# Four column quarters for past values and conditioning products, in alternating order

## The chip, the core and the metric

The kernel runs on one core of a Trainium2 chip. The metric is the device time of one execution in microseconds, from launch to the last write. It is compared as a median over several runs on the same chip, the kernel before beside the changed one. A profiled execution leaves a trace of each engine's instructions; all rows below are from it. TensorE is PE there (PEld its weight loads), VectorE is DVE, ScalarE ACT, GpSimd POOL, and SyncE SP.

## The reference, cut to what matters

One inference step of a one-layer decoder: a prompt of 1024 tokens and 8 sample sequences of 8 tokens each. Two parts of it are touched. The conditioning vectors (one of the prompt, eight of the samples: 9 rows) go through a product with a 1024 x 6144 matrix. And the sample sequences attend to 1024 past positions each, kept in pages of 128, with stick-breaking weights:

```python
mod = (jax.nn.silu(c) @ w_ada + b_ada)[:, None, :]
sh1, sc1, g1, sh2, sc2, g2 = jnp.split(mod, 6, axis=-1)
h = rms_norm(x, norm1_w) * (1 + sc1) + sh1
...
z = jnp.einsum('bqhd,bkhd->bhqk', q, k) * (SB_HEAD_DIM ** -0.5) + sb_bias
log_keep = jnp.where(mask, jax.nn.log_sigmoid(-z), 0.0)
after = lax.cumsum(log_keep, axis=3, reverse=True) - log_keep
w = jnp.where(mask, jnp.exp(jax.nn.log_sigmoid(z) + after), 0.0)
return jnp.einsum('bhqk,bkhd->bqhd', w, v)
```

After attention come a chunked scan (Mamba-2 SSD, 8 chunks of 128 prompt tokens and the samples), a merge of the two branches and a mixture of 16384 single-neuron experts, which takes the larger part of the time and is not touched.

## The kernel before

The program is a row of phases with a barrier of all engines between them: `ada_phase` (first third of the conditioning, first norm), `project_phase`, `attend_phase`, `ssd_phase` (the scan, and beside it the other two thirds of the conditioning), `merge_phase`, and then the experts. Within a phase each engine has its own program; the order of the work is written out by hand, and semaphores tie the engines together. TensorE takes its instructions as they are written.

**Conditioning.** The product is computed with the 9 conditioning rows as the weights that TensorE holds (128 x 9, eight chunks of the 1024 inputs) and the matrix as the moving data. `ada_phase` does 16 of the 48 blocks of 128 outputs, in four groups of four: for each group, eight accumulating matmuls of 512 columns (L578). Two groups stand ahead of the norm's sums of squares (`Norm.tensor`, L298) in TensorE's order, two behind them. VectorE copies each group's 9 rows out of the accumulators (L598); then 16 transposes (L591) turn them to 128 x 9 blocks, and VectorE adds the bias (L609) and goes on to the modulated norm, which ends the phase. SyncE loads the weights in the order: small inputs, groups 0 and 1, the two halves of x, groups 2 and 3, and the first weights of the next phase.

`ssd_phase` does the other 32 blocks, four in each chunk of the scan. `part_of_mod` (L1837) stands at the end of a chunk's work on TensorE, in two halves of 256 columns with eight matmuls each (L1844). After it come the next chunk's transposes (`transposed`, L1785), which wait for VectorE's update of the state (L2048), then `both` (L1795, L1796), `spread_out` (L1808) and the results of the chunk (L1823, L1824): each head has two matmuls, and even heads write columns 0 to 63 of the array, odd heads 64 to 127. VectorE's `keep_rows` copies the 9 rows of a chunk (L2028). After the last chunk 32 transposes turn them (L1876), VectorE adds the bias (L2065), and the sample sequences follow.

**Past values.** `attend_phase` walks over 4 pairs of heads (i), each pair with two heads (u) of 12 steps. A step on TensorE is: scores of the step after next (L1341), the two sums of this step (L1350, L1355), values of the last step (L1367), and then a piece of the samples' work if the step is its slot: scores of past keys in steps 0 to 3, their turning at 7, their sums at 15, and past values in steps 18 to 21 (one step later in the first iteration), two sequences in each. For a sequence, `past_values` adds eight products, one a page (L1305: 16 rows of weights, which are 2 heads x 8 tokens, against 128 keys x 128 columns), and one product with the new tokens (L1307). Even sequences stand at rows 0 to 15 of the accumulator, odd ones at 64 to 79. ScalarE copies the results out (`keep_values`, L1569), four transposes turn them (L1316), and ScalarE takes them (`take_past`, L1579). GpSimd loads the pages of values in two halves of four sequences (L1216). VectorE, beside the attention of the prompt, sweeps rows of the expert matrix for their largest value (L390).

Of the kernel before, what the change touches and what calls it, by code (L numbers as in the profile page):

```python
# [31 lines left out]
P = 128  # L32
# [4 lines left out]
LS = 8  # L37
# [54 lines left out]

C_ONE, C_NEG, C_NTRI, C_TRI, C_STRICT, C_ID, C_IOTA, C_BTRI, C_BSTRICT, C_SEQ, C_PAIR, C_SIDE = (
# [237 lines left out]

def modulated(dve, link, s, src, dst, shift, scaled, between=None):
# [190 lines left out]
def ada_phase(nc, a, s, sem):  # L523
# [7 lines left out]
    with ExitStack() as ctx:  # L531
        ring = ctx.enter_context(nc.sbuf_tensor("ada_ring", [P, MOD_FIRST, KC, P], F32))
        cond = ctx.enter_context(nc.sbuf_tensor("cond", [P, KC, N], F32))
        rows = ctx.enter_context(nc.sbuf_tensor("mod_rows", [N, MOD_FIRST, P], F32))
        cond_act = s["cond_act"]
        mod_ps = ctx.enter_context(nc.psum_tensor("mod_ps", [N, GROUPS, 512], F32))
# [5 lines left out]
        cond_ready = sem("cond_ready")  # L542
# [5 lines left out]
        with nc.Block() as block:  # L548
# [25 lines left out]
            def _(pe):  # L574
                def rows_of(g):
                    pe.wait_ge(ada_in[g], 16 * GROUP)
                    for k in range(KC):
                        mm = pe.matmul(mod_ps[:, g, :], cond_act[:, k, :], ring[:, g * GROUP:(g + 1) * GROUP, k, :],  # L578
                                       start=(k == 0), stop=(k == KC - 1))
                    mm.then_inc(mod_summed, 1)  # L580

                pe.wait_ge(small_in, 48)
                pe.wait_ge(cond_ready, 1)
# [6 lines left out]
                for c in range(MOD_FIRST):  # L590
                    mm = pe.transpose(turn_ps[:, c, :], rows[:, c, :], s["const"][0:N, C_ID:C_ID + N])  # L591
# [470 lines left out]
def attend_phase(nc, a, s, sem):  # L1062
# [4 lines left out]
    with ExitStack() as ctx:  # L1067
        def sb(name, shape):
# [32 lines left out]
            "p (x d) -> p x d", d=P)  # L1101
# [57 lines left out]
        with nc.Block() as block:  # L1159
# [79 lines left out]
            def _(pe):  # L1239
# [52 lines left out]
                def past_values(i, qs):  # L1292
                    if qs[0] == 0:
# [5 lines left out]
                    for q in qs:  # L1299
                        if q % (NSEQ // 2) == 0:  # L1300
                            pe.wait_ge(v_in[q * 2 // NSEQ], (i + 1) * (16 * NSEQ // 2 * NPAGE))
                        side = q % 2 * HD
                        res = op[side:side + ROWS, q // 2 * P:(q // 2 + 1) * P]
                        for j in range(NPAGE):
                            pe.matmul(res, w_s[:, j, q * ROWS:(q + 1) * ROWS], vp[:, q, j, :],  # L1305
# [2577 lines left out]
```

## Time and profile before

| what | us |
| --- | --- |
| median of 3 runs | 4362.17 (4357.04 to 4362.85) |
| the profiled execution | 4365.0 |
| its span, first to last instruction | 4363.3 |
| TensorE busy | 4139.6 (95%) |
| VectorE busy | 3215.7 (74%) |
| `ada_phase` | 0 to 71 |
| `attend_phase` | 717 to 1229, TensorE busy 465.9 |
| `ssd_phase` | 1229 to 1476, TensorE busy 215.7 |

Busy shares are of the whole span, and what a phase is bound by has to be read in the phase. A row of the timeline gives the start, the length from the first start to the last end, the engine, the line, the tiles and the count of instructions; in brackets stands the idle time of the engine ahead of it and what ended it. Matmuls are pipelined, so the length of a row holds the tail of its last one, and the next row may start before it ends. A row of windows gives the busy time of each engine with its count, then the granted clock of TensorE as a share of 2.4 GHz.

### The profile page before, as it was taken

To read this page: it belongs to the slowest core of one execution; us is meant where nothing else is said; L and a number is where in the kernel's file an instruction comes from. 1 tells how busy PE (TensorE), PEld (TensorE's weight loads), DVE (VectorE), ACT (ScalarE), POOL (GpSimd) and SP (SyncE) were. 2 spreads that over 40 slices of the span, in tenths; PEclk is the share of its full clock that TensorE was granted. 3 is DMA by queue.
4 is the path that set the end of the run, shared out by engine and by line. 5 is a ranking of instruction groups with operands and counts; after the bars stand their busy time and mean duration, and the time that the engine had idled before them with its cause. 6 is when DMAs were issued, how large, how long until landed. Compare 5 with 4: busy or idle time off the path is not lost. (4 is left out here: it accounts for less than half of the span.)

```text
span 4363.3 us, 68120 instructions
## 1 busy us (share of the span) xinstructions
PE 4139.6 (95%) x24791; PEld 2445.3 (56%) x24791; DVE 3215.7 (74%) x5703; ACT 1476.9 (34%) x2008; POOL 991.6 (23%) x1026
## 2 busy tenths in 40 slices
PE   6999898999988899799999999999999999999998
PEld 2666664444455476576556555656655555555554
DVE  4346444466678676666889988989968888888887
ACT  3333342333421333422334444444442222222222
POOL 0000112323300011000232223222213333333331
PEclk8999998999999699899999999999999999999999
DMA  5762775556445499744587778677779888888883
GB/s 222 245 213 102 250 266 183 162 173 184 140 131 159 177 334 333 259 153 139 202 287 268 290 258 312 252 275 280 275 268 338 299 294 288 299 302 294 285 301 126
DMA packets 425331, 1049.64 MB, mean 241 GB/s; under 512 B 38819, under 2 KB 209443, under 8 KB 416483
## 3 DMA queue, kind: packets, MB, share of 16 engines
q0 software_dynamic: 113472, 398.52, 27.5%
q1 hardware_dynamic: 251842, 402.99, 26.7%
q10 hardware_dynamic: 59744, 244.74, 14.9%
q8 instruction: 142, 2.33, 0.2%
q14 instruction: 131, 1.07, 0.1%
HBM read 819.85 MB, written 226.27 MB: 240 GB/s over the span
## 5 line engine op out<-in xcount | busy, mean ns | idle before, releaser
L503 PE MATMUL dot_ps<-h_parts,u_parts 128*128 128x416 f16 x6144 | 1110.8, 339 | 5.0 <-ACT gelu L3001 5.0
L503 PEld LDWEIGHTS dot_ps<-h_parts,u_parts 128*128 128x128 f16 x6144 | 593.3, 98 | 456.7 <-issue 6.2
L503 PE MATMUL totals_ps<-act_parts,v_parts 128*128 128x416 f16 x3072 | 548.0, 341 | 7.8 <-DVE h L3670 5.4
L516 PE MATMUL in_ps<-h_parts_in,in_parts 128*128 128x384 f16 (+1 forms) x3168 | 514.4, 319 | 4.5 <-DVE in_parts L919 4.5
L503 PE MATMUL totals_ps<-onehot_space,u_parts 128*128 128x416 f16 x2304 | 448.4, 340 | 5.7 <-DVEq L3757 5.7
L503 PEld LDWEIGHTS totals_ps<-act_parts,v_parts 128*128 128x128 f16 x3072 | 301.8, 98 | 250.4 <-issue 7.8
L3779 POOL DMA_INDIRECT rows_in<-in_v,row_space x204 | 299.6, 1469 | 508.6 <-DVE h L3679 495.8
L516 PEld LDWEIGHTS in_ps<-h_parts_in,in_parts 128*128 128x128 f16 x3168 | 310.5, 98 | 170.5 <-DVE in_parts L919 4.6
L2899 POOL DMA_INDIRECT u_rows_in<-tmp_u_rows,row_space x192 | 254.8, 1327 | 565.7 <-DVE row_dot L3263 535.5
L3001 ACT ACTIVATE gelu<-dot_ps,units 128x416 f32<-128x416 f32 x256 | 155.5, 607 | 614.8 <-PE dot_ps L503 601.8
L503 PEld LDWEIGHTS totals_ps<-onehot_space,u_parts 128*128 128x128 f16 x2304 | 225.8, 98 | 186.5 <-DVEq L3756 6.0
L3670 DVE SCALAR_TENSOR_TENSOR h<-totals_ps,sum_unit,h 128x416 f32<-128x416 f32 x372 | 237.7, 647 | 115.3 <-PE totals_ps L503 114.8
L3679 DVE SCALAR_TENSOR_TENSOR h<-rows_in,row_space,h 128x1024 f32<-128x1024 f32 x204 | 260.2, 1275 | 1.4
L3263 DVE CUSTOM_DVE_ANT_1 u_rows_in<-u_rows_in,h_parts 128x1024 f32<-128x1024 f32 x192 | 229.6, 1217 | 36.3 <-DMA u_rows_in<-tmp_u_rows,row_space 36.2
L3026 ACT ACTIVATE h<-w_ps 128x512 f32<-128x512 f32 x208 | 215.5, 1069 | 5.2 <-PE w_ps L2926 4.7
L3254 DVE SCALAR_TENSOR_TENSOR u_parts<-u_chunks,units,u_parts 128x1024 f16<-128x1024 f32 x126 | 161.6, 1283 | 71.7 <-ACT u_parts L2992 71.5
L3579 ACT ACTIVATE v_parts<-v_group,units 128x1024 f16<-128x1024 f32 x64 | 68.3, 1137 | 393.4 <-PE totals_ps L503 370.1
L1216 POOL DMA_DIRECT2D vp<-in_cache_v x256 | 137.4, 537 | 181.0 <-issue 181.0
L503 PE MATMUL totals_ps<-onehot_space,cand_space 128*128 128x416 f16 x768 | 177.1, 339 | 0.0
L3579 ACT ACTIVATE u_parts<-u_chunks,units 128x1024 f16<-128x1024 f32 x45 | 48.4, 1139 | 355.7 <-PE totals_ps L503 355.7
L503 PE MATMUL query_ps<-h_parts,onehot_space 128*128 128x384 f16 (+1 forms) x1080 | 168.5, 317 | 0.0
L372 POOL DMA_DIRECT2D merge_sweep<-in_u x64 | 34.0, 531 | 559.6 <-DMA x_again<-tmp_o 293.6
(476 smaller groups left out, 6395.2 us busy)
## 6 DMA issues: line engine op xcount, KB each, us to landing
u_chunks<-in_u SPq DMA_DIRECT2D x128, 512.0 KB, 6.5
tmp_g<-gelu ACTq DMA_DIRECT2D x128, 416.0 KB, 5.5
tmp_w<-h ACTq DMA_DIRECT2D x26, 2048.0 KB, 8.7
onehot_space<-tmp_g SPq DMA_DIRECT2D x32, 1664.0 KB, 7.4
attend_v_sweep<-in_v ACTq DMA_DIRECT2D x80, 512.0 KB, 3.9
tmp_u_rows<-proj_rows ACTq DMA_DIRECT2D x64, 512.0 KB, 5.3
merge_sweep<-in_u POOLq DMA_DIRECT2D x64, 512.0 KB, 7.0
tmp_u_rows<-merge_rows ACTq DMA_DIRECT2D x64, 512.0 KB, 6.3
```

What stands on the lines that cost most here:

```text
L503: mm = pe.matmul(bank, left(x), right(y), start=first and x == 0 and y == 0, stop=last and x == 1)
L516: mm = pe.matmul(bank(q), left(x), right(y, t0, n), start=first is not None and x == 0 and y == 0, stop=last is not None and x == 1)
L1216: pool.dma_start(vp[:, q, j, :], src).then_inc(v_in[part], 16)
L2899: pool.indirect_dma_start(row[n % RR], None, a["u_rows"].rearrange("n p d -> (n p) d"), bass.IndirectOffsetOnAxis(s["row_u"][:, n:n + 1], ...
L3001: act.activation(gl[:, r, t0:t0 + n], ps[:, q, 0:n], ACT.Gelu_apprx_tanh, scale=units[:, DOT_UNIT:DOT_UNIT + 1]).then_inc(gelu_done, 1)
L3026: act.activation(w_stage[:, r, :, k:k + 4].rearrange("p e t -> p t e"), w_ps[:, n % 4, :].rearrange("p (t e) -> p t e", e=NK), ACT.Copy, s ...
L3254: dve.scalar_tensor_tensor(u16[:, 1, r, :, :], u[:, r, :, :], units[:, U_SCALE:U_SCALE + 1], u16[:, 0, r, :, :], ALU.mult, ALU.subtract).t ...
L3263: dve.tensor_tensor_reduce(x.rearrange("p (k d) -> p k d", d=P), x.rearrange("p (k d) -> p k d", d=P), h_tok[n // FULL], 1.0, 0.0, ALU.mul ...
L3579: act.activation(v_part(r, 0, j), v[r][:, j, :], ACT.Copy, scale=units[:, V_SCALE:V_SCALE + 1]).then_inc(v_hi, 1)
L3670: ins = dve.scalar_tensor_tensor(x, ps[:, bank(at), 0:n], sum_unit[:, :], x, ALU.mult, ALU.add)
L3679: dve.scalar_tensor_tensor(to, x, s["row_coef"][:, n:n + 1], to, ALU.mult, ALU.add).then_inc(row_added, 1)
L3779: pool.indirect_dma_start(row[n % RR], None, a["v"].rearrange("g p j d -> (g p j) d"), bass.IndirectOffsetOnAxis(s["row_v"][:, n:n + 1], a ...
```

## The change

Past values: the eight sequences are taken in two sets of four. Sequence 4x + side of set x writes rows 32 side to 32 side + 15 of the accumulator, that is quarter `side` of TensorE's columns, and the products alternate over the four quarters. A slot now holds half the pages (part 0 or 1) of four sequences rather than all pages of two; the new tokens' products stand behind the second half. ScalarE copies four pieces of 256 columns rather than two of 512, and two transposes turn them rather than four.

Conditioning: the 9 rows of weights are widened to 32 with zeros (`widened`, on VectorE, once in each phase: a reduction, a memset and a copy). Input chunk k writes quarter k mod 4, so that four partial sums of two chunks each stand in the four quarters. VectorE copies 128 rows rather than 9, and in place of a transpose a matmul with a 0/1 matrix (`fold`, 128 x 9) adds the four quarters and turns them. In the scan, eight matmuls of 512 columns replace 16 of 256.

```diff
+COLS_G = 32
...
+def widened(dve, link, s, wide, fold):
+    same = s["const"][:, C_ID:C_ID + P].rearrange("p (j q) -> p q j", q=COLS_G)[:, 0:1 + NSEQ, :]
+    link.mark(dve.tensor_reduce(fold[:, :], same, AX.X, ALU.add))
+    link.link(dve.memset(wide[:, :, :], 0.0))
+    return dve.tensor_copy(wide[:, :, 0:1 + NSEQ], s["cond_act"][:, :, :])
...
                     for k in range(KC):
-                        mm = pe.matmul(mod_ps[:, g, :], cond_act[:, k, :], ring[:, g * GROUP:(g + 1) * GROUP, k, :],
-                                       start=(k == 0), stop=(k == KC - 1))
+                        rows_k = slice(k % 4 * COLS_G, (k % 4 + 1) * COLS_G)
+                        mm = pe.matmul(mod_ps[rows_k, g, :], wide[:, k, :],
+                                       ring[:, g * GROUP:(g + 1) * GROUP, k, :], start=(k < 4), stop=(k >= 4),
+                                       skip_group_check=True)
...
-                pe.wait_ge(cond_ready, 1)
+                pe.wait_ge(widened_, 1)
...
                 for c in range(MOD_FIRST):
-                    mm = pe.transpose(turn_ps[:, c, :], rows[:, c, :], s["const"][0:N, C_ID:C_ID + N])
+                    mm = pe.matmul(turn_ps[:, c, :], rows[:, c // GROUP, c % GROUP, :], fold[:, :], start=True, stop=True)
...
-                    dve.tensor_copy(rows[:, g * GROUP:(g + 1) * GROUP, :].rearrange("q c m -> q (c m)"),
-                                    mod_ps[:, g, :]).then_inc(rows_ready, 1)
+                    dve.tensor_copy(rows[:, g, :, :].rearrange("q c m -> q (c m)"), mod_ps[:, g, :]).then_inc(rows_ready, 1)
...
+                dve.wait_ge(small_in, 48)
+                dve.wait_ge(cond_ready, 1)
+                widened(dve, link, s, wide, fold).then_inc(widened_, 1)
...
+                    def res(side):
+                        return op[side * 32:side * 32 + ROWS, x * P:(x + 1) * P]
+
+                    for j in range(part * NPAGE // 2, (part + 1) * NPAGE // 2):
+                        for side in range(4):
+                            q = x * 4 + side
+                            pe.matmul(res(side), w_s[:, j, q * ROWS:(q + 1) * ROWS], vp[:, q, j, :],
+                                      start=(j == 0 and x == 0), stop=False, skip_group_check=True)
+                    if part == 1:
+                        for side in range(4):
+                            q = x * 4 + side
+                            mm = pe.matmul(res(side), new_rows[:, i, q * ROWS:(q + 1) * ROWS],
+                                           s["v_tok"][0:TS, TILES, i * P:(i + 1) * P],
+                                           start=False, stop=True, skip_group_check=True)
+                        mm.then_inc(op_done, 1)
...
-                    for x in range(NSEQ // 2):
+                    for x in range(NSEQ // 4):
                         mm = pe.transpose(op[:, x * P:(x + 1) * P], o_rows[:, x, :], const[:, C_ID:C_ID + P])
...
-                        past_values(i, (2 * (x - at["values"]), 2 * (x - at["values"]) + 1))
+                        past_values(i, (x - at["values"]) // 2, (x - at["values"]) % 2)
...
-                    for e in range(2):
-                        rows = slice(e * HD, e * HD + ROWS)
-                        ins = act.copy(o_rows[rows, :, :], op[rows, :].rearrange("p (x d) -> p x d", d=P))
+                    for e in range(4):
+                        rows = slice(e * 32, e * 32 + ROWS)
+                        ins = act.copy(o_rows[rows, :, :],
+                                       op[rows, 0:NSEQ // 4 * P].rearrange("p (x d) -> p x d", d=P))
...
+                def part_of_mod(c):
+                    pe.wait_ge(ada_in, c * 16 + 16)
+                    pe.wait_ge(mod_kept, c + 1)
                     for k in range(KC):
-                        mm = pe.matmul(mod_ps[:, own.start * P:own.stop * P], s["cond_act"][:, k, :], ring[:, own, k, :],
-                                       start=(k == 0), stop=(k == KC - 1), skip_group_check=True)
+                        rows_k = slice(k % 4 * COLS_G, (k % 4 + 1) * COLS_G)
+                        mm = pe.matmul(mod_ps[rows_k, :], wide[:, k, :], ring[:, :, k, :],
+                                       start=(k < 4), stop=(k >= 4), skip_group_check=True)
+                    mm.then_inc(mod_summed, 1)
...
                 for c in range(NMOD - MOD_FIRST):
-                    mm = pe.transpose(turned[:, c, :], mod_rows[:, c, :],
-                                      const[0:1 + NSEQ, C_ID:C_ID + 1 + NSEQ])
+                    mm = pe.matmul(turned[:, c, :], mod_rows[:, c, :], fold[:, :], start=True, stop=True,
+                                   skip_group_check=True)
...
-                dve.sem_inc(mod_kept, 1)
+                widened(dve, link, s, wide, fold).then_inc(mod_kept, 1)
```

How the instructions stand on TensorE in the second iteration of attention, from the sums of one value step to the first product of the next but one. `op_ps` is the accumulator of past values, `vp` the pages, `z_ps` and `o_ps` belong to the prompt's attention; a row gives the line, the tiles and the count. Before:

```order
L1367 MATMUL o_ps<-wgt,v 64x256
L1305 MATMUL op_ps<-vp,z_rows 16x128 x8
L1307 MATMUL op_ps<-v_tok,z_new 16x128
L1305 MATMUL op_ps<-vp,z_rows 16x128 x8
L1307 MATMUL op_ps<-v_tok,z_new 16x128
L1341 MATMUL z_ps<-q,k 128x512
L1350 MATMUL z_ps<-soft,const 128x512
L1355 MATMUL z_ps<-later,const 128x384
L1367 MATMUL o_ps<-wgt,v 64x384
L1305 MATMUL op_ps<-vp,z_rows 16x128 x8
```

After (line numbers are those of the changed kernel, some 14 to 21 higher):

```order
L1386 MATMUL o_ps<-wgt,v 64x256
L1322 MATMUL op_ps<-vp,z_rows 16x128 x16
L1360 MATMUL z_ps<-q,k 128x512
L1369 MATMUL z_ps<-soft,const 128x512
L1374 MATMUL z_ps<-later,const 128x384
L1386 MATMUL o_ps<-wgt,v 64x384
L1322 MATMUL op_ps<-vp,z_rows 16x128 x16
L1327 MATMUL op_ps<-v_tok,z_new 16x128 x4
L1360 MATMUL z_ps<-q,k 128x512
```

The 16 products of the pages that one step issues are the same number; they were two runs of eight, each with its new tokens' product behind it, and are now one run of 16 over four quarters, with four new tokens' products in every second step.

The second place is TensorE at the end of the scan's last chunk. `y_ps` takes the results and then the turned conditioning, `acs_ps` the conditioning products, `xt_ps` the state. Before:

```order
L1823 MATMUL y_ps<-seg,xdt 64x128
L1824 MATMUL y_ps<-grow,st 64x128
L1833 MATMUL xt_ps<-xend,btok 128x512 x2
L1844 MATMUL acs_ps<-ada_rest,cond_act 9x256 x16
L1876 MATMUL y_ps<-const,h 128x9 x32
L1785 MATMUL xt_ps<-const,xc 64x128 x8
```

After:

```order
L1844 MATMUL y_ps<-seg,xdt 64x128
L1845 MATMUL y_ps<-grow,st 64x128
L1854 MATMUL xt_ps<-xend,btok 128x512 x2
L1863 MATMUL acs_ps<-ada_rest,cond_wide_ssd 32x512 x8
L1893 MATMUL y_ps<-fold_ssd,h 128x9 x32
L1806 MATMUL xt_ps<-const,xc 64x128 x8
```

Eight matmuls of 512 columns stand where 16 of 256 stood, and the 32 transposes of 9 rows are 32 products over 128 rows.

## Rows read from the trace of the kernel before

**Rows 1.** Groups by form: line, engine, tiles, count | busy us, mean ns.

```profile
L1305 PE MATMUL op_ps<-vp,z_rows 128*16 128x128 f32 x512 | 61.5, 273 | 0.0
```

**Rows 2.** Busy time in two windows: PE, PEld, DVE, ACT, POOL, clock, DMA.

```profile
897.00:912.00 15.00, 14.41 (x39) 5.19 (x38) 14.56 (x23) 7.65 (x13) 6.44 (x12) 1.00 0.80 251
945.00:976.00 31.00, 31.00 (x176) 17.18 (x176) 17.50 (x27) 8.71 (x15) 0.62 (x1) 1.00 0.44 126
```

**Rows 3.** Timeline of TensorE in attention, second iteration: start, length, what, count.

```profile
946.95 1.92 PE L1305 MATMUL op_ps<-vp,z_rows 128*16 128x128 f32 x16
948.80 0.39 PE L1307 MATMUL op_ps<-v_tok,z_new 64*16 64x128 f32 x2
949.12 1.92 PE L1305 MATMUL op_ps<-vp,z_rows 128*16 128x128 f32 x16
...
951.29 1.12 PE L1341 MATMUL z_ps<-q,k 64*128 64x512 f32 x2
```

**Rows 4.** Timeline of the first phase, ScalarE and TensorE, in order of time.

```profile
21.86 4.11 ACT L268 ACTIVATE h<-x 128x1088 f32<-128x1088 f32 x4 [15.19 <-DMA x<-in_x]
26.91 14.89 PE L298 MATMUL sum_ps<-h,const 128*128 128x384 f32 x48
27.29 4.11 ACT L268 ACTIVATE h<-x 128x1088 f32<-128x1088 f32 x4 [1.31 <-DMA x<-in_x]
...
41.74 13.90 PE L578 MATMUL mod_ps<-ada_ring,cond_act 128*9 128x512 f32 x32
56.41 1.15 PE L591 MATMUL mod_turned<-const,mod_rows 9*128 9x9 f32 x16 [0.77 <-DVE mod_rows L598]
```

**Rows 5.** Timeline of TensorE in the scan, results of one chunk.

```profile
1308.51 0.39 PE L1824 MATMUL y_ps<-grow,st 128*64 128x128 f32 x4
1308.73 0.44 PE L1823 MATMUL y_ps<-seg,xdt 128*64 128x128 f32 x4
...
1310.87 2.16 PE L1808 MATMUL ab_ps<-const,dta 128*128 128x128 f32 x16 [0.61 <-DVE seg L1990]
```

**Rows 6.** Timeline of the scan, TensorE and VectorE around the conditioning products.

```profile
1297.76 7.07 PE L1844 MATMUL acs_ps<-ada_rest,cond_act 128*9 128x256 f32 x32
...
1303.03 1.22 DVE L2048 TENSOR_TENSOR st<-st,xt_ps 128x1024 f32<-128x1024 f32 x1
1304.77 1.09 PE L1785 MATMUL xt_ps<-const,xc 128*128 128x128 f32 x8
...
1316.83 7.08 PE L1844 MATMUL acs_ps<-ada_rest,cond_act 128*9 128x256 f32 x32
```

**Rows 7.** Waits of VectorE in the scan: us in total, times, longest.

```profile
DVE seg L1990 <- ACT grow L1933: 5.4, 6, 0.9
```

**Rows 8.** Timeline and issues of the first iteration's pages of values.

```profile
829.52 1.92 PE L1305 MATMUL op_ps<-vp,z_rows 128*16 128x128 f32 x16
831.32 0.54 POOL L1216 DMA_DIRECT2D vp<-in_cache_v  x1 [0.60 <-issue]
...
vp<-in_cache_v POOLq DMA_DIRECT2D x28, 64.0 KB, 3.5
```

**Rows 9.** Timeline of ScalarE at the end of an iteration of attention.

```profile
978.39 1.15 ACT L1569 COPY h<-op_ps 16x512 f32<-16x512 f32 x2
980.72 0.69 ACT L1630 ACTIVATE wgt<-z_ps,bias_a 128x512 f32<-128x512 f32 x1 [1.18 <-PE z_ps L1355]
```

**Rows 10.** Timeline of TensorE: small products with full fp32 weights.

```profile
658.52 1.85 PE L785 MATMUL dt_ps<-wdt,h 128*128 128x16 f32 x16
```

**Rows 11.** Timeline and window after a wait of TensorE in the scan.

```profile
1250.12 0.46 PE L1823 MATMUL y_ps<-seg,xdt 128*64 128x128 f32 x4 [4.62 <-DVE xend L2038]
1250.20:1253.20 3.00, 3.00 (x32) 3.00 (x32) 3.00 (x9) 0.00 (x0) 0.00 (x0) 0.54 0.02 5
```

**Rows 12.** Timeline of the scan's end, VectorE and TensorE.

```profile
1398.09 0.68 DVE L2028 COPY h<-acs_ps 9x512 f32<-9x512 f32 x1 [2.39 <-PE acs_ps L1844]
1398.83 2.33 PE L1876 MATMUL y_ps<-const,h 9*128 9x9 f32 x32 [0.77 <-DVE h L2028]
```

More of the change, by code:

```diff
@@ L533, in ada_phase @@
         cond = ctx.enter_context(nc.sbuf_tensor("cond", [P, KC, N], F32))
-        rows = ctx.enter_context(nc.sbuf_tensor("mod_rows", [N, MOD_FIRST, P], F32))
+        rows = ring[:, 0:MOD_FIRST:GROUP, 0:GROUP, :]
         cond_act = s["cond_act"]
-        mod_ps = ctx.enter_context(nc.psum_tensor("mod_ps", [N, GROUPS, 512], F32))
+        wide = ctx.enter_context(nc.sbuf_tensor("cond_wide", [P, KC, COLS_G], F32))
+        fold = ctx.enter_context(nc.sbuf_tensor("fold", [P, N], F32))
+        mod_ps = ctx.enter_context(nc.psum_tensor("mod_ps", [P, GROUPS, 512], F32))
         turn_ps = ctx.enter_context(nc.psum_tensor("mod_turned", [P, MOD_FIRST, N], F32))
@@ L1290, in past_sums, with past_values @@
                     mm.then_inc(sp_done, 1)
-                def past_values(i, qs):
-                    if qs[0] == 0:
+                def past_values(i, x, part):
+                    if x == 0 and part == 0:
                         pe.wait_ge(s_w_ready, i + 1)
@@ L1298, in past_values @@
                             pe.wait_ge(s_o_taken, i)
[L1299 to L1305, printed above, removed]
-                                      start=(j == 0), stop=False, skip_group_check=True)
-                        mm = pe.matmul(res, new_rows[:, i, q * ROWS:(q + 1) * ROWS],
-                                       s["v_tok"][0:TS, TILES, i * P:(i + 1) * P],
-                                       start=False, stop=True, skip_group_check=True)
-                        if q % (NSEQ // 2) == NSEQ // 2 - 1:
-                            mm.then_inc(op_done, 1)
+                    if part == 0:
+                        pe.wait_ge(v_in[x], (i + 1) * (16 * NSEQ // 2 * NPAGE))
+                    def res(side):
[12 more added lines that the diff above has]
+                        mm.then_inc(op_done, 1)
                 def turn_values(i):
                     pe.wait_ge(o_kept, i + 1)
-                    for x in range(NSEQ // 2):
+                    for x in range(NSEQ // 4):
                         mm = pe.transpose(op[:, x * P:(x + 1) * P], o_rows[:, x, :], const[:, C_ID:C_ID + P])
@@ L1574, in take_past @@
                     at = slice(i, i + 1) if isinstance(i, int) else bass.ds(i, 1)
-                    src = op[:, :].rearrange("p (x e r) -> p x e r", e=2, r=HD)
+                    src = op[:, 0:NSEQ // 4 * P].rearrange("p (x e r) -> p x e r", e=4, r=32)
                     for g in range(2):
                         rows = slice(g * HD, (g + 1) * HD)
-                        to = o_s[rows, at, :].rearrange("p o (x e l) -> p (o x) e l", e=2, l=LS)
+                        to = o_s[rows, at, :].rearrange("p o (x e l) -> p (o x) e l", e=4, l=LS)
                         ins = act.copy(to, src[rows, :, :, g * LS:(g + 1) * LS])
@@ L1717, in ssd_phase @@
         ring = sb("ada_rest", [P, RING, KC, P])
-        HALF_RING = RING // 2
-        mod_ps = acs_ps[0:1 + NSEQ, :]
-        mod_rows = s["h"][0:1 + NSEQ, :, :].rearrange("q k t -> q (k t)")[:, 0:(NMOD - MOD_FIRST) * P].rearrange(
+        wide = sb("cond_wide_ssd", [P, KC, COLS_G])
+        fold = sb("fold_ssd", [P, 1 + NSEQ])
+        mod_ps = acs_ps[:, :]
+        mod_rows = s["h"][:, :, :].rearrange("q k t -> q (k t)")[:, 0:(NMOD - MOD_FIRST) * P].rearrange(
             "q (c m) -> q c m", m=P)
@@ L1868, in _ @@
                     state(c)
-                    part_of_mod(c, 0)
-                    part_of_mod(c, 1)
+                    part_of_mod(c)
                 pe.wait_ge(mod_kept, TILES + 1)
```

11 lines of the change are left out of this document (2 added, 9 removed).

## The prediction

> **What bounds the kernel now.** I read the groups of instructions first, to see how much the touched matmuls weigh, then the busy windows and the timeline of TensorE around each of the three places that the change touches. The past-value products alone hold TensorE for 61.5 us [rows 1]. Every fp32 matmul of the program is two instructions on the engine (256 past-value products stand as x512).
>
> Attention: two windows of the same iteration, one without past values and one around them, must be read side by side. Without them 15.0 us hold 14.41 us of TensorE and 14.56 of VectorE; with them 31.0 us hold 31.00 of TensorE and 17.50 of VectorE [rows 2]. TensorE alone bounds the stretch with past values, and VectorE waits there. The timeline shows a block: 16 instructions in 1.85 us, then the two of the new rows, the same again for the next sequence, and the following product starts 4.34 us after the block's first (946.95 to 951.29) [rows 3]. There are 4 blocks in an iteration and 4 iterations: 16 x 4.34 = 69.4 us, all on the path.
>
> Conditioning, first part: TensorE works from 26.91 (sums of squares, 14.89 us) and 41.74 (products, 13.90 us) with hardly a gap, and the end of this chain, the turned rows at 56.41, lets VectorE go on [rows 4]. Second part (the scan over chunks): a chunk's products take 7.07 us of TensorE, a chunk is 19.07 us long (1297.76 to 1316.83) and VectorE works through it but for one wait of 0.9 us, for a ScalarE result whose own source TensorE could only start once VectorE had made room (its 0.61 us) [rows 5 to 7]. There VectorE is the bound.
>
> **The change, part by part.**
> *How fast do quarters run?* The trace has halves: in the scan, the results of even heads go to columns 0 to 63 and of odd heads to 64 to 127, and two heads' instructions run at once. Four instructions pass each 0.22 us (1308.51 to 1308.73), 55 ns each [rows 5], though the program issues all four of one head before the next head's. A product of the same 128 columns with one column group takes 1.75 us for 16, or 109 ns [rows 3] (1.85 less the 0.10 of the switch that follows). So the engine overlaps separate column groups fully at two, and looks far enough ahead in the program to find them. Four are not shown. The bounds are 27 ns (109/4) and 109 ns; the nearest row is 55 ns. I take 27 ns: at two groups the overlap was complete, each instruction read its own moving data, and nothing in those rows shows a limit that the third group would meet. The Trainium skill speaks of this in "TensorE: Matmul & The Clock Gate", Part 3 (packing small matmuls): three column groups gained 2.38 times there, that is 0.79 of the full factor. By that share four would gain 3.2 times, 34 ns, and the attention term below would be some 4 us smaller; no row here shows three or four.
>
> *Past values.* An even block becomes 32 instructions, 32 x 0.027 = 0.87, plus 0.10 for a switch: 0.97 us. An odd block adds 8 instructions of the new rows, with 0.10 for the switch to 64 rows: 1.29. The mean is 1.13, so 3.21 us less in each of 16 blocks, 51.4. But VectorE comes near: TensorE's 31.0 would be 31.0 - 12.8 = 18.2, VectorE has 17.5 in it. In the window without past values the length was 0.44 above the larger of the two; with 0.5 added, 18.7 instead of 31.0 [rows 2]: 12.3 x 4 = **-49.2 us**. The values must have landed: in the first iteration the last page is issued at 831.32 and lands 3.5 later, 834.8; it is wanted by the third block, which would start two steps of 4.7 us (18.7/4) after 829.52, at 838.9 [rows 8]. Covered, with 4 us to spare. ScalarE's four copies of 256 columns replace two of 512 (0.58 each); it sits idle 1.18 us before its next step [rows 9], so nothing, at worst 1.2 x 4.
>
> *Conditioning, first part.* VectorE's three new operations come before any weights are there: nothing. The first two groups of products end well before ScalarE's first square at 22.9 (21.86 + 1.03), so the sums can start there instead of 26.91; four rounds of 1.86 reach 30.3, then they wait for the last square at 31.4 (27.29 + 4.11), and 24 instructions of 0.31 end at 38.9 [rows 4]; I take 39.2, as the pause before 22.9 may leave a slow start. The weights of the last two groups: the second half of x came 5.43 us after the first for 2.18 MB, so 4.19 MB more land 10.5 us later, at 37.8; in time. Their 32 instructions took 13.90; at a quarter 3.5, to 42.7. Copy and wait as before 0.77, turning at 43.5. The turning is now 16 full products with 128 x 128 weights; the nearest row is 16 instructions with such weights and 16 columns in 1.85 us, 116 ns each [rows 10], so 32 take 3.7 and end at 47.2. Before: 56.41 + 1.15 = 57.56. **-10.4 us**, from -7 (two groups at once) to -11.5.
>
> *Conditioning, second part.* In the loop VectorE bounds, so 7.07 becoming 1.8 frees TensorE and no time. It costs some: TensorE would end the products at 1299.6 and wait for the state, 1303.03 + 1.22 [rows 6], 4.6 us. After such a gap of 4.62 us (before 1250.12) the granted clock was 0.54, the 1.2 GHz level, for the next 3.0 us [rows 11], about 1.4 to 1.5 us of work lost. TensorE has 0.5 us (1304.25 against 1304.77) and 0.61 us to give before VectorE notices: 0.4 a chunk, 7 chunks, **+2.8**, between 0 and the rival below. At the end, the last products now precede VectorE's copy, which loses its 2.39 us wait; but 64 instructions of 116 ns, 7.4 us, replace the 2.33 of 32 transposes [rows 12]: **+2.7**, and **+1.5** if they too start at the low clock. VectorE's three preparations come while it waits for TensorE anyway: nothing, at most 2.
>
> Sum: -49.2 - 10.4 + 2.8 + 2.7 + 1.5 = **-52.6 us**. The profiled execution took 4365.0 us (span 4363.3), 2.8 above the median of 4362.17. So 4365.0 - 52.6 = 4312.4 there, and 4309.6 as a median: 4310.
>
> **Rivals.**
> 1. *Only two run at once* (a limit that two groups don't reach). For: 55 ns is the fastest 128-column fp32 rate in these rows. Against: no sign of a limit in them. Blocks of 1.85 and 2.39, mean 2.12: 2.22 x 16 = 35.5 gained; first part 7.0; second part +6: -36.5, so 4326.
> 2. *No overlap, no penalty*: only blocks' switches fall away (about -4), the fuller turning adds 2.5 and 2.7: 4363, no change.
> 3. *Slower: each change of column group drains the array.* Place: every product, now alternating. Price: the 0.10 us of a switch in [rows 3], which there goes with a change from 128 to 64 rows. 288 products in attention, 64 and 32 in conditioning: 384 x 0.10 = 38 us, with no overlap left to pay for it, plus rival 2's +1: 4401. It decides from the point at which a drain exceeds the overlap it prevents; [rows 5] speak against it, where halves alternate at 55 ns.
> 4. *The clock takes the scan.* If the pauses left the low level in force for all of a chunk, TensorE's other 11.4 us of a chunk (19.07 - 7.07 - 0.61) would be 22.8, with the products at that level 26.3 against 19.1: 7.2 x 7 = 50, less the 2.8 counted: 4357, no change that can be told. For: the row with 0.54. Against: it lasted 3 us. The Trainium skill, "TensorE: Matmul & The Clock Gate", in the section on HAM oscillation, has this as a rule that speaks against the change: bursts of matmuls with waits between them are throttled again at each wait. By that rule every chunk starts slow; the row at 1250 agrees that it happens after a 4.62 us wait.
>
> **Numbers.** Forecast 0.64, rival 1 0.23, rival 2 0.04, rival 3 0.05, rival 4 0.04. The forecast's own range is 4299 (51.4 + 11.5 gained, only the fuller turning lost: 4302, and 3 for the spread of runs) to 4318 (41 ns, halfway from 27 to the nearest row). With rival 1 inside, 4299 to 4328 holds a bit over 8 in 10. About 0.2% (9 us) is what a measurement can tell from no change: faster 0.87 (forecast and rival 1), same 0.08 (rivals 2 and 4), slower 0.05 (rival 3).
>
> **What would show it.** Past-value instructions about 27 ns apart, blocks of 1.0 and 1.3 us, and a window of four value steps of 18 to 19 us instead of 30.7; the turned conditioning at 47, not 56.4; chunks of the scan still 19.1 to 19.5 apart, with a low clock at their start; 64 turning instructions in 7 to 9 us. The prediction fails if past-value instructions stay 55 or 109 ns apart, if VectorE or a page of values is waited for by TensorE in the value steps, or if the chunks grow by more than 1 us.

## The result and the profile after

The changed kernel takes 4330.06 us as a median of four runs (4326.98 to 4331.69), beside 4362.37 for the kernel before (4357.04 to 4362.85): a ratio of 0.9926, 95% interval 0.9914 to 0.9939. It is faster by 32 us, where 52.6 were forecast; the time lies 12 us above the forecast's own range (4299 to 4318) and 2 us above the one that takes in the first rival (to 4328). The profiled execution is the fastest of the four, 4326.98 us with a span of 4325.3, against 4365.0 and 4363.3 before. So 38.0 us of difference can be looked for in the two traces; the medians differ by 32.3, and the 6 us between the two figures are spread of the runs.

Where it went, by the first product of each phase on TensorE (for the scan the first of L1795, L1816 after, which comes 2.9 us behind the phase's first instruction there):

| stretch | before | after | forecast | measured |
| --- | --- | --- | --- | --- |
| start to the first product of `project_phase` | 83.4 | 74.3 | -10.4 | -9.1 |
| `project_phase` (not touched) | 635.1 | 633.5 | 0 | -1.5 |
| `attend_phase` | 517.5 | 474.1 | -49.2 | -43.3 |
| `ssd_phase` | 235.9 | 255.4 | +7.0 | +19.4 |
| merge and experts (not touched) | 2891.4 | 2888.0 | 0 | -3.4 |
| sum | 4363.3 | 4325.3 | -52.6 | -38.0 |

The last row but one says nothing on the change: over all eleven traces of this case that stretch lies between 2886.5 and 2892.1 us, and `project_phase` between 633.4 and 636.0.

The groups of TensorE by form answer to [rows 1] (line, engine, tiles, count | busy us, mean ns of one | idle before). Line numbers are those of the changed kernel:

```profile
L1322 PE MATMUL op_ps<-vp,z_rows 128*16 128x128 f32 x512 | 17.1, 274 | 0.0
L1863 PE MATMUL acs_ps<-ada_rest,cond_wide_ssd 128*32 128x512 f32 x128 | 15.4, 598 | 0.0
L1893 PE MATMUL y_ps<-fold_ssd,h 128*128 128x9 f32 x64 | 13.8, 362 | 3.5 <-DVE h L2045 3.5
```

The past-value products hold TensorE for 17.1 us instead of 61.5: four quarters do run at once. One instruction still takes 274 ns; only their starts lie closer. But the new turning in the scan, 64 small instructions, costs 13.8 us.

**Attention.** The window over four value steps that answers to the second of [rows 2] (the same 176 instructions of TensorE) and the stretch behind it, then the timeline of a block with its new tokens, which answers to [rows 3]:

```profile
924.82:943.14 18.32, 18.32 (x176) 7.97 (x176) 15.75 (x26) 8.72 (x15) 0.00 (x0) 1.00 0.63 187
950.00:1035.30 85.30, 78.80 (x195) 32.09 (x194) 57.18 (x120) 35.81 (x71) 35.36 (x66) 0.90 0.67 204
```

```profile
1039.89 1.07 PE L1322 MATMUL op_ps<-vp,z_rows 128*16 128x128 f32 x32
1040.88 0.41 PE L1327 MATMUL op_ps<-v_tok,z_new 64*16 64x128 f32 x8
1041.22 1.12 PE L1360 MATMUL z_ps<-q,k 64*128 64x512 f32 x2
```

A block of 32 starts 0.99 us ahead of what follows (0.97 forecast, or 1.33 with the new tokens against 1.29), and the four steps take 18.3 us instead of 31.0, where 18.7 were forecast. TensorE is busy all the time, and VectorE, which was to set the length, for 15.75 us of it. The second window is the stretch between the past values of one pair and those of the next. It holds no past values at all, and it is longer than before, with a lower clock:

```profile
983.00:1066.80 83.80, 76.18 (x196) 30.93 (x194) 57.15 (x120) 35.68 (x71) 34.85 (x66) 0.94 0.68 206
```

That is the kernel before: 83.8 us at a granted clock of 0.94, against 85.3 at 0.90 after. VectorE has the same 57.2 us of work in both.

At the end of the first pair stands a wait that was not there before (TensorE, then SyncE's issues):

```profile
836.84 0.44 PE L1335 MATMUL op_ps<-const,h 128*128 128x128 f32 x2
841.64 2.92 PE L1360 MATMUL z_ps<-q,k 64*128 64x128 f32 x6 [4.36 <-DMA k<-k_out]
```

```profile
799.74 36.68 SPq L1183 DMA_DIRECT2D h<-in_cache_k  x32
836.72 0.56 SPq L1188 DMA_DIRECT2D q<-tmp_proj  x1
837.38 0.53 SPq L1189 DMA_DIRECT2D k<-k_out  x1
```

SyncE issues the keys of the next pair behind the pages of past keys, some 1.15 us each; before, TensorE came to those keys at 862.1, and they had been issued at 850.9. Now it comes at 837.3, and they are issued at 837.4.

**First phase.** The timeline that answers to [rows 4]:

```profile
22.90 17.43 PE L299 MATMUL sum_ps<-h,const 128*128 128x384 f32 x48 [4.63 <-ACT h L269]
40.26 3.64 PE L589 MATMUL mod_ps<-ada_ring,cond_wide 128*32 128x512 f32 x32
44.72 3.74 PE L603 MATMUL mod_turned<-fold,ada_ring 128*128 128x9 f32 x32 [0.81 <-DVE ada_ring L610]
```

**Scan.** A chunk that answers to [rows 6] (TensorE), the wait of VectorE in it, and the granted clock behind TensorE's pause:

```profile
1255.12 1.94 PE L1806 MATMUL xt_ps<-const,xc 128*128 128x128 f32 x8 [4.85 <-DVE st L2065]
1258.13 2.98 PE L1829 MATMUL ab_ps<-const,dta 128*128 128x128 f32 x16
1261.03 0.45 PE L1844 MATMUL y_ps<-seg,xdt 128*64 128x128 f32 x4
...
1268.83 1.92 PE L1863 MATMUL acs_ps<-ada_rest,cond_wide_ssd 128*32 128x512 f32 x16
1275.60 1.94 PE L1806 MATMUL xt_ps<-const,xc 128*128 128x128 f32 x8 [4.85 <-DVE st L2065]
```

```profile
1260.71 2.19 DVE L2007 TENSOR_SCALAR seg<-ab_ps,acs_all 128x128 f32<-128x128 f32 x8 [0.28 <-ACT grow L1950]
1264.81 2.16 DVE L2007 TENSOR_SCALAR seg<-ab_ps,acs_all 128x128 f32<-128x128 f32 x8 [1.91 <-ACT grow L1950]
```

```profile
1255.00:1257.00 2.00, 1.88 (x9) 1.91 (x10) 2.00 (x8) 0.00 (x0) 0.00 (x0) 0.50 1.00 408
1257.00:1259.00 2.00, 2.00 (x12) 2.00 (x11) 1.97 (x4) 0.37 (x1) 0.00 (x0) 0.50 0.05 21
1259.00:1261.00 2.00, 2.00 (x13) 1.91 (x12) 1.72 (x5) 0.60 (x1) 0.00 (x0) 0.68 0.62 155
1261.00:1263.00 2.00, 2.00 (x34) 1.80 (x33) 1.90 (x8) 0.60 (x1) 0.00 (x0) 1.00 1.19 315
```

The products take 1.92 us instead of 7.07, as forecast, and then TensorE waits 4.85 us for VectorE's state. It resumes at half speed (0.50), and what took 3.47 us from the first transpose to the first result (1304.77 to 1308.24 before) takes 5.91 (1255.12 to 1261.03). The low level holds for 6.8 us (1253.4 to 1260.3). VectorE feels 1.3 us of it: its waits in a chunk are 2.2 us instead of the 0.9 of [rows 7]. A chunk lasts 20.48 us (1255.12 to 1275.60) instead of 19.07.

The end of the scan, which answers to [rows 12]:

```profile
1348.48 1.92 PE L1863 MATMUL acs_ps<-ada_rest,cond_wide_ssd 128*32 128x512 f32 x16
1353.86 13.82 PE L1893 MATMUL y_ps<-fold_ssd,h 128*128 128x9 f32 x64 [3.45 <-DVE h L2045]
```

### The profile page after: what moved, and what is told of

It reads as the page before. It is cut to its first block and busy times, and to the rows that moved or that the text cites. A ratio compares the mean times of both kernels' runs of the same rounds, so it can differ in the third digit from the quotient of the medians.

```text
span 4325.3 us, 67958 instructions
## 1 busy us (share of the span) xinstructions
PE 4064.7 (94%) x24703; PEld 2418.0 (56%) x24703; DVE 3217.6 (74%) x5709; ACT 1478.8 (34%) x2016; POOL 989.3 (23%) x1026
## 3 DMA queue, kind: packets, MB, share of 16 engines
q1 hardware_dynamic: 251842, 402.99, 26.8%
```

## The experiments

The theory from the traces: the scan's part costs time because TensorE, relieved, pauses and loses its clock; attention falls short of its forecast through a late transfer and through the clock at the heads. The first four kernels separate the parts.

**The scan as before.** The diff of the scan is taken back, the rest of the change stays:

```diff
-                    part_of_mod(c)
+                    part_of_mod(c, 0)
+                    part_of_mod(c, 1)
...
-                    mm = pe.matmul(turned[:, c, :], mod_rows[:, c, :], fold[:, :], start=True, stop=True,
-                                   skip_group_check=True)
+                    mm = pe.transpose(turned[:, c, :], mod_rows[:, c, :],
+                                      const[0:1 + NSEQ, C_ID:C_ID + 1 + NSEQ])
```

> The changed kernel, but with the conditioning products of the scan, their copy and their turning as in the kernel before (16 products of 256 columns a chunk, 32 transposes); attention and the first phase stay changed. Theory (the scan's part of the change costs time: chunks 20.48 us instead of 19.07, and the turning 13.8 us instead of 2.33, both at TensorE's low clock): the scan phase falls from 261.0 us back to about 241.5, chunks are 19.07 us again, and the time is 4330.1 - 19.5 = 4310.6. Rival (the scan phase is longer for another reason, for example the clock or the transfers that the faster attention leaves behind): the scan stays near 261 us and the time near 4330. In between, 4318 to 4322, if the two share it.

Measured: 4312.52 us (4309.06 to 4315.34), ratio 0.9882 [0.9867, 0.9897]. The chunks are 19.07 us again. A window over the loop (101 us; TensorE, weight loads, VectorE, ScalarE, GpSimd, clock):

```profile
1229.00:1330.00 101.00, 97.94 (x758) 64.15 (x757) 95.71 (x197) 23.36 (x30) 0.00 (x0) 1.00 0.53 166
```

and the same stretch of the changed kernel:

```profile
1229.00:1330.00 101.00, 76.75 (x642) 61.25 (x634) 89.39 (x189) 23.01 (x30) 0.00 (x0) 0.83 0.53 166
```

TensorE does more and waits less, the clock stays at 1.00, and VectorE, which bounds the loop, gets 95.7 us of work done rather than 89.4. Without the scan's part the change is worth 51 us rather than 32.

**The scan alone.** The kernel before with only that part:

> The kernel before with the scan's part of the change alone. Theory (its cost is its own): the scan phase grows from 241.5 to about 261 us and the time from 4362.4 to about 4382. If the recorded prediction's own terms for the scan were right (+7.0 in all) and the rest came from the other parts: about 4369. If the scan's part gains time by itself: under 4362.

Measured: 4378.92 us (4375.89 to 4384.89), ratio 1.0036 [1.0022, 1.0049], 15.5 us slower, nearer to the theory's 4382 than to the 4369 of the prediction's own terms. The part loses by itself: the phase takes 253.5 us against 235.9. From one of its first seven chunks to the next it is 20.24, 20.35, 20.42, 20.44, 20.46 and 20.47 us: they approach the 20.48 of the changed kernel, in which each chunk has one stretch of low clock (6.8 us) and one of high (13.7). From the phase's first instruction on TensorE to its first state product it is 24.5 us here, as before, but 26.3 to 26.8 in the kernels whose attention is changed and whose scan is as before; so those 2 us at the phase's start are not the scan's doing. The granted clock differs there: it is low until 3.7 us behind that first instruction here and before, until 6.1 in the changed kernel.

**The pause filled.** If the clock is the cause, giving TensorE its old amount of work must help, useless as that work is:

```diff
-                    for k in range(KC):
+                    for at in range(4 * KC):
+                        k = at % KC
```

> The changed kernel, but each chunk's conditioning products in the scan are issued four times over (each pass starts its sums afresh, so the result is that of the last pass): TensorE is as busy as before, 4 x 1.8 = 7.2 us a chunk, and no longer idle for 4.85 us while VectorE works. Theory (the pause costs the clock, the clock costs the chunk): the granted clock stays at 1.00 through the loop, chunks are 19.1 us instead of 20.48, 9 to 10 us less in the loop, and the turning starts at the high clock, 8 to 13 us instead of 13.8: 4315 to 4321. Rival (the chunk grew for another reason: the copy of 128 rows, an order of waits): chunks stay at 20.5 us or grow, time 4330 or above, though TensorE does four times the products.

Measured: 4320.01 us (4315.71 to 4321.47), ratio 0.9898 [0.9883, 0.9914]: 10 us faster than the changed kernel, with four times the products. Chunks take 19.08 us (1227.06 to 1246.14), without a pause behind them:

```profile
1227.06 7.07 PE L1864 MATMUL acs_ps<-ada_rest,cond_wide_ssd 128*32 128x512 f32 x64
1234.07 1.09 PE L1806 MATMUL xt_ps<-const,xc 128*128 128x128 f32 x8
...
1347.49 11.81 PE L1894 MATMUL y_ps<-fold_ssd,h 128*128 128x9 f32 x64 [0.81 <-DVE h L2046]
```

The copy of 128 rows, the other suspect, is still there (0.68 us, where that of 9 rows took 0.67), and the granted clock over the loop is 1.00 again:

```profile
1229.00:1330.00 101.00, 97.39 (x938) 58.78 (x930) 95.74 (x199) 23.36 (x30) 0.00 (x0) 1.00 0.54 166
```

So the clock is what lengthened the chunks. The turning takes 11.8 us even now that it does not follow a long pause: it starts at the high clock and is at the low one from 1349.7 on, with no pause of TensorE but the 0.81 us in the row.

**The keys ahead.** The scan as before, and on SyncE the next pair's first keys ahead of the last quarter of the pages:

```diff
-                        load_pages(i, part)
+                        if part == 0:
+                            load_pages(i, part)
+                    load_pages(i, 1, range(NSEQ // 2, NSEQ * 3 // 4))
                     for u in range(2):
                         sp.wait_ge(pv_done, (i - 1) * (2 * NSTEP) + (u + 1) * NSTEP)
                         load(i * 2 + u, u)
+                        if u == 0:
+                            load_pages(i, 1, range(NSEQ * 3 // 4, NSEQ))
```

> As the kernel with the scan as before, and on SyncE the queries and keys of the next pair's first head are loaded ahead of the last 16 of the 64 pages of past keys rather than behind them. Theory (in the first iteration of attention the faster TensorE reaches the next pair's first scores before its keys, which stand behind the pages at 1.16 us each, are there: 4.36 us idle, then scores at the low clock, 2.92 us instead of 1.56): the wait is gone, 4.4 + 1.4 = 5.8 us less than without it, about 4305. Rival 1 (another transfer or VectorE is late right behind it): 0 to 2 us less, 4309 to 4311. Rival 2 (the pages that now come later are missed by the scores of past keys): slower, above 4311.

Measured: 4306.06 us (4302.56 to 4308.14), ratio 0.9867 [0.9852, 0.9882], 6.5 us less than with the keys behind.

```profile
838.99 0.44 PE L1339 MATMUL op_ps<-const,h 128*128 128x128 f32 x2
839.36 1.56 PE L1364 MATMUL z_ps<-q,k 64*128 64x128 f32 x6
```

The wait is gone, and the scores behind it take 1.56 us, not 2.92. The first pair's stretch of past values falls from 25.1 to 19.7 us.

**Does the alternating order matter?** Two other orders of the same products, both in the changed kernel. Quarter by quarter:

```diff
-                    for j in range(part * NPAGE // 2, (part + 1) * NPAGE // 2):
-                        for side in range(4):
+                    for side in range(4):
+                        for j in range(part * NPAGE // 2, (part + 1) * NPAGE // 2):
```

> The changed kernel, but the 16 page products of a slot are issued quarter by quarter (four products, eight instructions, of one quarter in a row) instead of alternating. Theory A (products of different quarters overlap only where they stand close to each other in the program, so the alternating order carries the gain): a block of 32 instructions takes from 1.75 us (55 ns each) up to 3.5 us (109 ns each) instead of 0.99, 16 blocks, time 4342 to 4370. Theory B (the engine looks far enough ahead, as it did over four instructions of one half in the scan's results; only the quarters matter): 0.99 us a block, 4330.

and two quarters at a time:

```diff
-                    for j in range(part * NPAGE // 2, (part + 1) * NPAGE // 2):
-                        for side in range(4):
+                    for pair in range(2):
+                        for at in range(NPAGE):
+                            j, side = part * NPAGE // 2 + at // 2, pair * 2 + at % 2
```

> The changed kernel, but a slot's page products alternate first over quarters 0 and 1 (16 instructions), then over quarters 2 and 3. Theory A (overlap needs nearness in the program): two at once, 55 ns an instruction, 1.75 us a block instead of 0.99, 16 blocks, +12 us: 4342; this is also the price of the recorded prediction's first rival. Theory B (the engine looks 16 instructions ahead): 0.99 us a block, 4330.

Measured: 4339.62 us (4338.33 to 4341.02), ratio 0.9952 [0.9936, 0.9967], and 4329.59 (4328.19 to 4331.29), ratio 0.9926 [0.9911, 0.9942]. A block and what follows it, quarter by quarter:

```profile
1039.78 2.40 PE L1322 MATMUL op_ps<-vp,z_rows 128*16 128x128 f32 x32
1042.12 1.12 PE L1360 MATMUL z_ps<-q,k 64*128 64x512 f32 x2
```

and two at a time:

```profile
1041.23 1.51 PE L1323 MATMUL op_ps<-vp,z_rows 128*16 128x128 f32 x32
1042.67 0.41 PE L1328 MATMUL op_ps<-v_tok,z_new 64*16 64x128 f32 x8
```

That is 2.34 us or 73 ns an instruction, and 1.44 us or 45 ns, against 0.99 us when alternating. The first block lies within theory A's range (1.75 to 3.5 us), the second between the two theories (1.75 and 0.99). The engine does overlap what is not adjacent, since eight in a row still do better than 109 ns, but only so far. In the first kernel the starts of a block form four series of eight, 109 ns apart in each, and each series begins 0.45 us after the last, together with its fifth instruction: taken as the four quarters, the next one's first starts ahead of three that the program has before it. So TensorE does not start products strictly as they are written. The blocks of the first kernel cost 16 x 1.35 = 22 us more than the changed kernel's, and its time is only 9.6 longer; those of the second cost 16 x 0.45 = 7 us more, and yet its time is the same. That it meets theory B's 4330 is chance. Part of the difference came back in the stretches between the pairs' past values: 83.8, 84.2 and 83.9 us in the first, 84.8, 84.0 and 84.0 in the second, against 85.1, 85.4 and 86.5.

**The heads filled.** Those stretches were the open half of attention's shortfall. Their work does not change with the order of past values; their clock does. At the start of each head TensorE waits 2.3 to 2.5 us for VectorE's first step, at a second head another 1.4 us, here with the keys ahead:

```profile
1061.46 0.80 PE L1373 MATMUL z_ps<-soft,const 128*128 128x128 f32 x2 [2.47 <-DVE soft L1516]
1117.46 0.49 PE L1373 MATMUL z_ps<-soft,const 128*128 128x128 f32 x2 [2.27 <-DVE soft L1516]
1120.36 1.22 PE L1373 MATMUL z_ps<-soft,const 128*128 128x256 f32 x2 [1.36 <-DVE soft L1516]
```

The next kernel has the scan as before, the keys ahead, and idle products in those waits:

```diff
+                    def fill(times):
+                        if u == 0:
+                            pe.wait_ge(s_w_ready, i)
+                        else:
+                            pe.wait_ge(s_o_taken, i)
+                        to = zp[:, 0:P] if u == 0 else op[:, 0:P]
+                        for _ in range(times):
+                            pe.matmul(to, const[:, C_ID:C_ID + P], const[:, C_ID:C_ID + P], start=True, stop=True,
+                                      skip_group_check=True)
...
+                        if later_pair and n == 0:
+                            fill(9)
+                        if later_pair and n == 1 and u == 1:
+                            fill(5)
```

> The kernel with the scan as before and the keys ahead (4306.1), and nine idle products (128x128 by the identity, into a bank that is free) ahead of the first sums of each head of the last three pairs, five more ahead of the second sums of each second head, where TensorE waits 2.3 to 2.5 and 1.4 us for VectorE. Theory (these pauses let the clock fall, and the steps behind them then run at the low level: 17 to 20 us of low clock an iteration, more than the 10 of the kernel before, which is where attention's gain fell short): the low stretches at the heads go, and each iteration loses 3 to 6 us: 4290 to 4298. Rival 1 (VectorE bounds these steps anyway): 4306 within 2. Rival 2 (the idle products run at the low clock themselves and are in the way): 4308 to 4315.

Measured: 4291.28 us (4290.78 to 4294.67), ratio 0.9842 [0.9829, 0.9856]. It is the fastest kernel of the study, 14.8 us ahead of the same without idle products and 39 ahead of the changed kernel. The head and the stretch that answers to the window at 0.90 above:

```profile
1047.27 1.56 PE L1364 MATMUL z_ps<-q,k 64*128 64x128 f32 x6
1048.76 2.27 PE L1401 MATMUL zp_ps<-const 128*128 128x128 f32 x18
1051.31 0.49 PE L1373 MATMUL z_ps<-soft,const 128*128 128x128 f32 x2 [0.28 <-DVE soft L1531]
```

```profile
942.40:1024.10 81.70, 77.51 (x245) 34.37 (x248) 57.15 (x120) 35.93 (x72) 34.77 (x65) 1.00 0.74 215
```

The clock is 1.00 throughout this stretch and the next, with 3.4 us of the low level left in the one before, and the three stretches take 81.9, 81.7 and 81.3 us instead of 86.1, 85.4 and 86.5.

**The same in the kernel before.** Whether the idle products do anything but keep the clock:

> The kernel before, with the same idle products at the heads of the last three pairs and nothing else changed. Theory (the pauses at the heads cost the clock in the kernel before too, but less: 17.0, 10.2 and 10.2 us of low clock between the past values of one pair and the next, against 17 to 20 us in the changed kernel; with the clock up, the stretch from the end of one pair's past values to the start of the next one's takes 81.3 to 81.9 us in both): those three stretches fall from 84.9, 83.8 and 83.5 us to between 81.3 and 82.0, 6 to 7.5 us in all, 4355 to 4357, and against the kernel with the scan as before, keys ahead and heads filled the four past-value sections then differ by 12.9 us each, 51.6 in all. Rival (the idle products gained 14.8 us in the changed kernel for another reason, for example that they hide a wait): as much here, 4348; or nothing, 4363.

Measured: 4357.24 us (4354.40 to 4360.44, 11 runs) beside 4361.09, ratio 0.9990 [0.9981, 0.9999]. The clock is 1.00 in its stretches too:

```profile
980.10:1061.40 81.30, 77.47 (x242) 34.34 (x242) 57.13 (x120) 35.67 (x72) 34.52 (x65) 1.00 0.69 210
```

In its trace the three stretches take 80.8, 81.3 and 81.0 us, 9 us less in all. Timed, 3.9 us are left, with an interval from 0.4 to 8.3. The two profiled runs lie on opposite sides of their medians, 4354.84 us 2.4 below and 4365.0 us 3.9 above; what takes back the rest in the other runs is not shown. The rival that expected as much here as in the changed kernel (14.8 us) is out. With the clock up on both sides, the four stretches of past values differ by 12.9, 12.9, 12.9 and 12.7 us, and attention as a whole takes 506.9 us there against 457.9: 49.0 us less.

**The tail filled.** The samples' part of the scan runs at the low clock from end to end in both kernels, though TensorE is busy for 67 of its 74 us. In the changed kernel:

```profile
1354.00:1428.00 74.00, 66.89 (x429) 47.25 (x429) 28.91 (x52) 2.96 (x6) 0.00 (x0) 0.50 0.27 86
```

An attempt to lift it with a burst, on the kernel with the keys ahead:

```diff
+                for _ in range(3):
+                    pe.matmul(y_ps[:, 0:512], ident, const[:, 0:512], start=True, stop=True, skip_group_check=True)
                 pe.wait_ge(tail_in, TILES + 1)
```

> The kernel with the scan as before and the keys ahead (4306.1), and three idle products of 512 columns ahead of the sample sequences' results at the scan's end, where TensorE waits 5.92 us for VectorE; from there to the end of the phase the clock is at its low level (state products 3.78 us for four instructions, 1.9 at the high level). Theory (a full burst lifts the clock, and the work behind it keeps it up): 8 x 1.9 us for the state products and some for the small results, 15 to 20 us less: 4286 to 4291. Rival (the products of eight columns between the states let it fall again at once): 0 to 4 us less, 4302 to 4306.

Measured: 4305.22 us (4302.96 to 4307.35), ratio 0.9870 [0.9854, 0.9886], no difference from 4306.06, as the rival expected:

```profile
1356.59 5.49 PE L1912 MATMUL y_ps<-const 128*128 128x512 f32 x6
1362.58 1.15 PE L1916 MATMUL y_ps<-seg,xdt 64*64 64x64 f32 x32 [0.50 <-DVE xend L2103]
1363.65 1.11 PE L1922 MATMUL y_ps<-grow,h 128*64 128x8 f32 x32
1364.69 2.51 PE L1932 MATMUL xt_ps<-xend,bseq 64*128 64x512 f32 x4
1367.13 1.88 PE L1922 MATMUL y_ps<-grow,h 128*64 128x8 f32 x32
1368.94 3.78 PE L1932 MATMUL xt_ps<-xend,bseq 64*128 64x512 f32 x4
```

The first small results take 1.11 us, the next 1.88. The granted clock rose to 1.00 at 1362.6 and fell to 0.50 at 1366.0, within the work and with no pause of TensorE in between. That the products of eight columns made it fall, as the rival has it, is not shown.

## Why the prediction was wrong, point by point

- *How fast quarters run.* Taken as 27 ns an instruction between bounds of 27 and 109: right, 0.99 us for 32 or 28 ns from block to follower once the 0.10 of the switch is taken off. The first rival (two at once, 4326 us) names a time close to the measured one, but not its reason: four ran at once. The Trainium skill, "TensorE: Matmul & The Clock Gate", Part 3, has three column groups at 2.38 times; here four cut the engine's busy time by 61.5 / 17.1 = 3.6, ends and switches of the blocks included, and within a block four start in each 109 ns. The measurement decides.
- *What the order is for.* The prediction took from [rows 5] that the engine finds separate column groups far enough ahead. It does so only for a few instructions, as the two other orders showed. The change alternates, so the term was not hurt.
- *Past values, -49.2.* The four value steps took 18.3 us: 12.7 us were gained a pair, not 12.3, as VectorE never came to bound them and the half microsecond added for it was not needed. The stretches of past values gained 8.5, 12.9, 12.9 and 12.7 us, 47.0 in all. Two things were put at nothing and missed. The landing of the values' pages was looked at, but not the keys of the next pair on SyncE's queue: 4.36 us of waiting in the first pair. And 4.9 us were lost in the stretches between, where nothing changed but the clock; 1.3 us were gained ahead of the first past values. With the keys ahead and the clock held up on both sides, the term is 49.0. That it then meets the forecast's 49.2 is partly luck: the stretches of past values give 51.4 of it, and 2.4 are lost around them.
- *Conditioning, first part, -10.4.* Measured -9.1. The sums started at 22.90 as forecast, but at the low clock behind 4.63 us of waiting (0.50 over the first 5 us), and took 17.43 us where 16.3 stood. The possible "slow start" was given 0.3 us and took 1.4; products (3.64) and turning (3.74) came as worked out. The landing of the weights was worked out with two units of size mixed (2.18 and 4.19 MB; in one unit it is 37.5 and not 37.8), which changes nothing, as both are in time.
- *Conditioning, second part, the loop, +2.8.* **This term failed most.** Its mechanism was the one measured: VectorE bounds, TensorE pauses (4.6 us forecast, 4.85 measured), the clock falls. Its size was not. I took the low stretch from [rows 11], 3.0 us and 1.5 us lost, against 1.1 us of slack. In the chunk the low level held for 6.8 us, 2.44 were lost (5.91 for 3.47) and the slack took up 1.0, so it is 1.4 us a chunk and 9.6 over the loop. More than 1 us a chunk was one of the prediction's own signs of failure. A small difference of two larger numbers was trusted to a single row. The rule of the Trainium skill ("TensorE: Matmul & The Clock Gate", on HAM oscillation), bursts with waits between them start slow each time, was right here in every chunk; I kept it as a rival worth 50 us or nothing, where it was a matter of degree.
- *The scan's end, +2.7 and +1.5.* Measured +8.0. The 64 turning instructions took 13.82 us, 216 ns each, instead of 116, outside the 7 to 9 us that were to show it right: the duration came from [rows 10], at the high clock, with a low start allowed for. But the scan's end, from the turning on, runs at 0.50, and the filled kernel shows that even a high start leaves 11.8 us. A duration was taken from a stretch with another clock.
- *Not in the sum*: 1.8 us at the scan's start, which comes with the changed attention and not with the scan's part.

The traced miss is 14.6 us: 12.4 in the scan (6.8 loop, 3.8 end, 1.8 start), 5.9 in attention, 1.3 in the first phase, less 5.0 in phases that were not touched. The rest to 20.3 (52.6 forecast, 32.3 measured) is the spread of the runs. Why the low stretches at the heads are longer in the changed kernel (0.90 against 0.94), with the same work and nearly the same pauses, is not settled; idle products removing the difference shows only that it is the clock.

## What to carry to other kernels

Taking work off an engine that is not the bound can cost time, when its clock follows its work: before such a change, look at what it will wait for, and at the granted clock behind every pause already in the trace. Take each duration from a stretch at the clock that the new place will have. And when an engine gets faster, go through every queue that feeds it up to the next barrier, not only the transfers that the change names: here the transfer that came late belonged to the next pair.

## What the runs showed of the hardware

- Products of four column quarters overlap fully when they alternate: 0.99 us for 32, 109 ns between two of one quarter. Ahead of the written order the engine went only a few instructions: 73 ns each with eight of a quarter in a row. Starting strictly in program order, a quarter's eight would have taken 7 x 109 ns before the next could begin, over 3.0 us a block by this estimate; 2.34 were measured.
- At the heads the clock fell in or behind pauses of TensorE of 2.3 and 1.4 us with work between; idle products in them (2.27 us at a head) kept it at 1.00 and were worth 14.8 us.
- A busy engine need not keep its clock: at the scan's end 66.9 of 74 us were busy at 0.50, and a burst of 5.5 us lifted it for 3.4 us only.
- A loop can settle into the clock's alternation: chunks of the scan alone approached 20.47 us, one stretch of low and one of high clock in each.
